# The root of a final layer normalization: a power on GpSimd in place of ScalarE's root with a Newton step on VectorE

## What was changed

ScalarE no longer computes the root: its trial root (which loads the table ahead of time), the wait and the root go. VectorE's reciprocal and its two Newton instructions go. GpSimd, which already computes the first two normalizations' roots as a power of -0.5, does so here too, after its last gather. The Newton step left the root with a factor of -2, which a factor of -0.5 in the gains took back; that factor goes too. With them go the column for epsilon, two small buffers and two semaphores.

```diff
-    root_in = take("root_in", [P, 1])
-    root = take("root", [P, 4])
...
-    eps = take("eps", [P, 1])
...
         @block.gpsimd
...
+            pool.wait_ge(wide_var, 2)
+            nc.gpsimd.tensor_tensor(rstd[:, 0, 1:2], rstd[:, 0, 0:1], mhalf[:, 0:1], ALU.pow).then_inc(wide_root, 1)
...
         @block.scalar
...
-                if j == 2:
-                    nc.scalar.activation(gains[:, j, :], bank[2 + j][:], ACT.Copy, scale=-0.5).then_inc(gain_out, 1)
-                else:
-                    nc.scalar.copy(gains[:, j, :], bank[2 + j][:]).then_inc(gain_out, 1)
+                nc.scalar.copy(gains[:, j, :], bank[2 + j][:]).then_inc(gain_out, 1)
...
-            nc.scalar.activation(root_in[:], gate_s[:, 0, 0:1], ACT.Sqrt)
-            act.wait_ge(eps_filled, 1)
-            act.wait_ge(last_mean, 1)
-            nc.scalar.activation(root[:, 0:1], meanvar[:, 0, 1:2], ACT.Sqrt, bias=eps[:]).then_inc(wide_root, 1)
             act.wait_ge(final_done, HALVES)
...
         last_norm, on VectorE
...
-                nc.vector.bn_aggr(meanvar[:, 0, :], sums.rearrange("p (n s) -> p n s", n=HALVES * N)).then_inc(last_mean, 1)
-                dve.wait_ge(last_mean, 1)
-                step_of(nc.vector.tensor_scalar(rstd[:, 0, 0:1], meanvar[:, 0, 1:2], LN_EPS, None, ALU.add))
+                done(nc.vector.bn_aggr(meanvar[:, 0, :], sums.rearrange("p (n s) -> p n s", n=HALVES * N)))
+                nc.vector.tensor_scalar(rstd[:, 0, 0:1], meanvar[:, 0, 1:2], LN_EPS, None, ALU.add).then_inc(wide_var, 1)
                 for c, b in zip(halves, V_BANKS):
                     step_of(nc.vector.scalar_tensor_tensor(final[:, c], bank[b][:, 0:HALF_W], meanvar[:, 0, 0:1],
                                                            gains[:, 2, c], ALU.subtract, ALU.mult))
                 dve.wait_ge(wide_root, 2)
-                done(nc.vector.reciprocal(root[:, 1:2], root[:, 0:1]))
-                done(nc.vector.scalar_tensor_tensor(root[:, 2:3], root[:, 1:2], rstd[:, 0, 0:1], root[:, 1:2],
-                                                    ALU.mult, ALU.mult))
-                done(nc.vector.scalar_tensor_tensor(root[:, 3:4], root[:, 2:3], 3.0, root[:, 1:2],
-                                                    ALU.subtract, ALU.mult))
+                dve.wait_ge(chain.sem, chain.n)
                 for c in halves:
-                    nc.vector.scalar_tensor_tensor(final[:, c], final[:, c], root[:, 3:4], gains[:, 3, c],
+                    nc.vector.scalar_tensor_tensor(final[:, c], final[:, c], rstd[:, 0, 1:2], gains[:, 3, c],
                                                    ALU.mult, ALU.add).then_inc(final_done, 1)
```

More of the change, by code:

```diff
@@ L379, in encoder_layer @@
     half_ready, half_in = sem("half_ready"), [sem(f"half_in{i}") for i in range(HALVES)]
-    eps_filled, last_mean = sem("eps_filled"), sem("last_mean")
     final_done, stored = sem("final_done"), sem("stored")
@@ L1157, in _ @@
                 if u == 0:
-                    nc.vector.memset(eps[:], LN_EPS).then_inc(eps_filled, 1)
                     dve.wait_ge(x_out, N)
```

## The program it belongs to

```python
def layer_norm(x, g, b):
    xf = x.astype(jnp.float32)
    mu = jnp.mean(xf, -1, keepdims=True)
    xc = xf - mu
    var = jnp.mean(xc * xc, -1, keepdims=True)
    return (xc * lax.rsqrt(var + LN_EPS) * g + b).astype(x.dtype)
...
    h = layer_norm(DEEPNORM_ALPHA * h + mix, ln1_g[l], ln1_b[l])
    ffn = peer_ffn(h, peer_w_query[l], peer_sub_keys[l], peer_u[l], peer_v[l])
    h = layer_norm(DEEPNORM_ALPHA * h + ffn, ln2_g[l], ln2_b[l])
```

## Where the time went without the edit

| | before |
|---|---|
| time, median of 3 runs | 463.67 us (462.16 to 479.68) |
| span of the profiled execution, slowest core | 460.4 us |
| spans of the 8 cores | 455.7 to 460.4 us |
| granted TensorE clock, mean of the two dies | 0.820 and 0.821 |
| PE busy | 355.0 us (77%) |
| VectorE (DVE) busy | 193.0 us (42%) |
| ScalarE (ACT) busy | 140.5 us (31%) |
| GpSimd (POOL) busy | 90.9 us (20%) |
| DMA | 150.27 MB, mean 326 GB/s |

### Profiler output for the unedited kernel

The page is one execution under the profiler, slowest core; times in us unless marked ns, Lnnn a source line. Parts: engine busy times, 40 slices in busy tenths (PEclk is TensorE's granted clock), DMA queues, the critical chain, the costliest instruction groups (busy, mean ns, idle before and its releaser), DMA issues.

```text
span 460.4 us, 7466 instructions; the slowest of 8 cores (455.7 to 460.4 us)
## 1 busy us (share of the span) xinstructions
PE 355.0 (77%) x3110; PEld 177.8 (39%) x3110; DVE 193.0 (42%) x449; ACT 140.5 (31%) x276; POOL 90.9 (20%) x79
## 2 busy tenths in 40 slices
PE   1899999899999999999657772047646794879944
PEld 1444347374677555442222320013212271226511
DVE  4400362413322111100203448979999959941003
ACT  1521212112121211120002400279977744543000
POOL 1000000000000000000000485188323314854100
PEclk9999999999999999978665675566775556798867
DMA  7999999999999999999999999999999999999991
GB/s 204 333 353 337 348 341 327 322 340 337 342 344 344 339 337 330 331 342 332 340 344 346 340 313 333 343 342 344 342 336 337 323 342 339 337 332 344 333 307 55
DMA packets 22148, 150.27 MB, mean 326 GB/s; under 512 B 3067, under 2 KB 3483, under 8 KB 4268
## 3 DMA queue, kind: packets, MB, share of 16 engines
q1 hardware_dynamic: 12384, 87.17, 56.2%
q0 software_dynamic: 9360, 62.31, 40.1%
q10 hardware_dynamic: 370, 0.30, 0.3%
HBM read 154.31 MB, written 0.26 MB: 336 GB/s over the span
## 4 chain that ended last, share of the span: by engine, by line
PE 38%; DVE 22%; DMA 16%; issue 5%; ACT 4%; POOL 2%; DVEq 0%; POOLq 0%; ACTq 0%
DVE rows L1107 11%; PE bank L1423 7%; DMA ring<-w_query 6%; PE bank L1489 6%; DMA rows<-peer_v,half_row 6%; PE bank L1390 5%; DMA rows<-peer_u,pick_row 4%; DVE same_row L1203 4%; PE bank L1517 3%; PE bank L1663 3%; PE bank L1322 3%; PE bank L1275 2%; PE bank L1655 2%; PE bank L1269 2%; POOL rows L593 1%
## 5 line engine op out<-in xcount | busy, mean ns | idle before, releaser
L1642 PE MATMUL bank<-same_row,laid_coefs 128*96 128x512 bf16 (+3 forms) x144 | 53.1, 512 | 34.9 <-DVE same_row L1208 33.1
L1107 DVE CUSTOM_DVE_ANT_0 rows<-rows,x_rep 128x2048 f32<-128x2048 f32 x32 | 73.1, 2289 | 15.1 <-DMA rows<-peer_u,pick_row 15.1
L791 ACT ACTIVATE unread<-same_row 128x2048 uint8<-128x2048 bf16 (+15 forms) x48 | 65.8, 1371 | 33.3 <-DVE same_row L1208 27.4
L593 POOL DMA_INDIRECT rows<-peer_u,pick_row x32 | 43.8, 1368 | 58.8 <-DVE pick_row L1153 49.3
L589 POOL DMA_INDIRECT rows<-peer_v,value_row x31 | 41.0, 1324 | 55.4 <-DVE pre L1107 40.0
L1663 PE MATMUL bank<-rows,row_coef 128*32 128x256 f32 x512 | 40.4, 447 | 9.0 <-DMA rows<-peer_v,value_row 6.1
L1642 PEld LDWEIGHTS bank<-same_row,laid_coefs 128*96 128x96 bf16 x144 | 20.0, 163 | 68.7 <-issue 56.6
L564 POOL TENSOR_TENSOR rms<-rms,mhalf 128x4 f32<-128x4 f32 x1 | 1.0, 1016 | 180.3 <-DVE rms L1045 180.3
L1605 PE MATMUL bank<-ring,h1T 128*32 128x256 f32 x256 | 26.7, 521 | 11.1 <-DMA ring<-w_query 4.8
L1489 PE MATMUL bank<-probsT,h 128*128 128x512 f32 (+2 forms) x72 | 31.6, 565 | 0.0
L1312 PE MATMUL bank<-ring,hT 128*128 128x512 f32 x64 | 30.2, 615 | 0.4 <-ACT hT L617 0.4
(11 more groups left out here) (219 smaller groups left out, 385.0 us busy)
## 6 DMA issues: line engine op xcount, KB each, us to landing
ring<-w_q SPq DMA_DIRECT2D x16, 1024.0 KB, 30.9
ring<-w_v SPq DMA_DIRECT2D x16, 1024.0 KB, 30.6
ring<-w_out SPq DMA_DIRECT2D x16, 1024.0 KB, 16.3
ring<-w_query SPq DMA_DIRECT2D x16, 1024.0 KB, 30.2
ring<-w_k SPq DMA_DIRECT2D x12, 1024.0 KB, 32.4
ring<-w_k_rot SPq DMA_DIRECT2D x4, 1024.0 KB, 19.7
h<-x SPq DMA_DIRECT2D x4, 512.0 KB, 7.9
keysT<-keys_t SPq DMA_DIRECT2D x1, 1024.0 KB, 19.3
```

The source lines that it names most:

```text
L593: nc.gpsimd.indirect_dma_start(rows[g % ROW_SLOTS][:], None, peer_u, bass.IndirectOffsetOnAxis(pick_row[:, k:k + 1], 0)).then_inc(row_in[g ...
L791: nc.scalar.activation(unread[n % 2][:, 0:(last - first) * P], same_part(j, half, first, last).rearrange("p k q -> p (k q)"), ACT.Copy, ac ...
L1107: nc.vector.tensor_tensor_reduce(u_rows[:], u_rows[:], x_rep[:], 1.0, 0.0, ALU.mult, ALU.add, pre[:, k:k + 1]).then_inc(dotted, 1)
L1642: ins = nc.tensor.matmul(bank[g][0:PARTS * OWN, (lo - g * BUNCH) * P:], laid_coefs[j // BUNCH % len(laid_coefs)][:, j % BUNCH].rearrange(" ...
```

## Measured

The kernel needs nearly the same time, 0.44% more.

| | before | after |
|---|---|---|
| time, median of 24 runs each | 464.05 us | 467.09 us |
| ratio after/before | | 1.0044, 95% interval 1.0027 to 1.006 |
| span of the profiled execution, slowest core | 460.4 us | 461.8 us |
| spans of the 8 cores | 455.7 to 460.4 us | 458.9 to 461.8 us |
| variance instruction starts, to the end of the span (slowest core) | 460.4 - 455.83 = 4.6 us | 461.8 - 455.35 = 6.4 us |

The ratio leaves disturbed runs out (10 of the 24 after) and the medians, 3.0 us apart, do not. So the ratio is the number to go by: the kernel became slower by 0.44%, 2.0 us of 464, and a ratio of 1 lies outside the interval. Half a microsecond less was forecast.

A forecast was written before the change was run, and what follows sets the result against it. The 16 DMA engines were taken to bound most of the span, and from 453.5 us one thin chain ending on VectorE. Multiplying passes starting 0.52 us earlier took 463.67 us to a forecast 463.1 us, within 460.9 to 465.6.

The forecast's parts named there:

- the power hidden behind VectorE's two subtracting passes: Last normalization: GpSimd's power usable at 456.72 us, subtracting passes end at 456.76 us, so it hides by some 0.04 us.
- The three tiny instructions of VectorE: Reciprocal and two Newton instructions between subtracting and multiplying passes of the last normalization, filling 0.56 us; the change removes them.
- far less than 2% either way: Whole kernel: 0.5 us of 463.67 is 0.1%; chances 0.01 faster by over 2%, 0.97 within, 0.02 slower.
- What is saved on VectorE there should be saved in the end.: From 453.5 us the slowest core runs one thin chain, finally VectorE until the stores leave; its 0.52 us saving shortens the kernel.
- a late or slow power: GpSimd's power starts late or is held by VectorE: multiplying passes 0.9 us later, 464.6 us; slower by over 2%: 0.02.
- 0.52 us: Start of the last normalization's multiplying passes: near 456.80 us instead of 457.32 us.
- 0.04 us between the subtracting and the multiplying passes: Last normalization on VectorE: subtracting passes end at 456.76 us, multiplying passes start near 456.80 us.

## Review

### Why the prediction was wrong

**The main cause.** The kernel became slower by 0.44% (1.0027 to 1.006), 2.0 us, because GpSimd's closing drain moved behind its new last instruction. A drain is the instruction with which each engine closes the program. Begun after its 65 gathers have landed, GpSimd's takes 5.4 us. Before, it stood right behind the last gather, ran while the last rows were in flight and ended 4.0 us before SyncE was through with the stores. With the power (the reciprocal root, moved to GpSimd) behind the gathers it begins at 455.6 us and ends at 461.6 us, and the program waits 2.4 us for it with all results already stored. From the variance to the end it was 4.57 us before and 6.45 us after, 1.9 us more, which is the whole loss within its interval. With a mere 0.10 us memset put there in the kernel before, which nobody waits for, the kernel took 1.0032 of its time (1.0016 to 1.0047). With the power left out of the changed kernel, so that no root was computed, it took 0.9976 of the kernel before (0.9948 to 1.0003), with a drain put ahead of the power 0.9993 (0.9972 to 1.0015).

**What was right.** The prediction had the power hidden behind VectorE's two subtracting passes. It was: it started 0.25 us after the variance instruction and took 0.57 us, and without it the multiplying pass started only 0.01 us earlier. The three tiny instructions of VectorE did come off its chain. And the change is worth far less than 2% either way.

**The step that failed.** "What is saved on VectorE there should be saved in the end." This took VectorE's chain and the stores for the only path to the end, in the kernel after as in the one before. The program ends when the last of all engines has closed. Before, that was SyncE, at 460.2 us, with ScalarE through at 458.7 and GpSimd at 456.2; the change moved GpSimd's drain behind the variance and made it the last, 2.4 us behind SyncE. The 0.44 us saved on VectorE's chain is real, but the end no longer hangs on that chain. The drain was put at nothing in the sum, and the range, 460.9 to 465.6 us, had no term for it; the median time was 467.09 us. Of the 3.0 us by which the medians differ, the ratio bears out 2.0.

**The way to slower that was named** was a late or slow power (464.6 us). It didn't happen; the power was on time on all cores. The cost was looked for on the path from the power to its reader, while the cost lay in what stood behind the power on its own engine.

**A term a little too large.** 0.52 us was forecast to come off VectorE's chain. From the start of the variance to that of the multiplying passes it was 1.49 us before and 1.05 us after, so 0.44 us came off. The sum had 0.04 us between the subtracting and the multiplying passes; the chain of waits after the change shows 0.10 us there (456.30 to 456.40 us), with VectorE's wait for its own last pass in it.

**Could it have been read beforehand?** In part. The trace of before has GpSimd's drain: 29.7 us long from 426.5 us, ending 2.7 us after the last gather had landed. That it outlasts the gathers shows that it is not a formality, and that it stands behind whatever is GpSimd's last instruction follows from the program. That it costs 5.4 us when it starts after everything has landed is in no row of before.

**Open.** Why a drain that begins while gathers are in flight ends only 2.7 us after the last landing (456.2 against 453.48 us; 2.6 to 2.8 us on all cores), and one that begins after all landed takes 5.4 us: some of the work seems to run ahead in the first case, but how much, and on which gathers, was not measured. The Trainium skill, "DMA: Bandwidth & Descriptors", section "SWDGE vs HWDGE vs iDMA", says that descriptors of transfers issued from GpSimd are made by software on its own cores. A price per gather on GpSimd's closing drain fits with that; no run here shows what the drain does inside. "GPSIMD Engine Reference" of the Trainium skill, section "Instruction dispatch", has another cost of nearly the same size, about 6 us (5.95) for the first call after new code is loaded. It is not this one: with 38 of the 65 gathers given to SyncE the drain was 2.9 us, with all of them given to it 0.65 us, with the same power at the end.

### What to carry to other kernels

This program ended with the last engine's closing drain, not with its last store. Before an instruction is added behind the last transfer of an engine, read that engine's closing rows and how much they have to spare. After gathers issued by GpSimd its drain had about 0.08 us of work for each, 5.4 us for 65: let nothing of GpSimd's come late, or put a drain of its own ahead of the late instruction so that the work is done while the last rows are in flight (the ratio to the kernel before was 0.9993 with it and, measured apart, 1.0044 without). With 27 gathers the drain of 2.9 us still fitted into the time that the stores took. An idle engine is free only if what must follow its last instruction also fits.

### What the runs showed of the hardware

GpSimd's drain at the end of the program took 6.01 us behind 65 gathers, 2.91 us behind 27 and 0.65 us behind none, a power of 0.55 to 0.57 us included each time, while SyncE's took 7 ns. In the trace a drain's row begins while the instruction ahead of it still runs (the drain's at 455.6 us, the power's at 455.60 us in the kernel after). Time alone doesn't work the debt off, as the price of a gather was the same after both pauses: GpSimd stood idle for 43 us between its last gather and its power in the kernel with 27 gathers, and for 26 us in the kernel after. A drain does: behind an added one, the closing drain fell to 0.68 us, 0.57 us of it the power. Where a drain stood right behind the gathers, it ended 2.6 to 2.8 us after the last bytes had landed, on all 8 cores.
